# Another order of the 272 columns in the split matmuls of four stages

**Trace summary.** How to read it: one execution, slowest core, us unless ns; L and a number is a source line. 1 busy time by engine, 2 the same in 40 slices (tenths; PEclk the granted TensorE clock), 3 DMA queues, 4 the chain that set the end, 5 groups by cost and what they waited for, 6 DMA issues and landing times.

```text
span 1356.6 us, 24729 instructions
## 1 busy us (share of the span) xinstructions
PE 1350.0 (100%) x9873; PEld 1289.1 (95%) x9873; DVE 1010.7 (75%) x1613; ACT 709.1 (52%) x1167; POOL 295.4 (22%) x313
## 2 busy tenths in 40 slices
PE   9999999999999999999999999999999999999998
PEld 9999999999999888899999999999999999988886
DVE  6788766656987988778877876766557885898843
ACT  7565544434756555544444664544435565655543
POOL 1136000023152000132355744000023533120000
PEclk9999999999999999999999999999999999999999
DMA  8334665665443655565543455555554553566552
GB/s 279 125 125 158 191 192 185 190 186 162 136 157 126 214 190 194 170 197 181 163 134 125 155 186 158 185 174 171 170 172 150 183 161 121 172 199 189 189 184 77
DMA packets 220457, 229.72 MB, mean 169 GB/s; under 512 B 13664, under 2 KB 207704, under 8 KB 220344
## 3 DMA queue, kind: packets, MB, share of 16 engines
q1 hardware_dynamic: 219232, 226.24, 52.1%
q10 hardware_dynamic: 1112, 1.90, 0.6%
HBM read 226.80 MB, written 1.33 MB: 168 GB/s over the span
## 4 chain that ended last, share of the span: by engine, by line
PE 99%; DMA 0%; issue 0%; DVE 0%; ACT 0%; ACTq 0%; DVEq 0%
PE ps L591 28%; PE ps L589 21%; PE ps L590 20%; PE ps L586 8%; PE ps L584 6%; PE ps L1148 2%; PE ps L1147 2%; PE ps L1146 1%; PE ps L650 1%; PE ps L649 1%; PE ps L651 1%; PE ps L917 1%; PE ps L787 1%; PE ps L992 1%; PE ps L775 0%; PE ps L1080 0%
## 5 line engine op out<-in xcount | busy, mean ns | idle before, releaser
L1188 ACT ACTIVATE uh<-raw 128x1024 fp32r<-128x1024 f32 (+4 forms) x452 | 446.8, 999 | 441.4 <-PE ps L591 380.5
L1785 DVE TENSOR_TENSOR ul<-raw,uh 128x1024 fp32r<-128x1024 f32 (+3 forms) x448 | 529.8, 1190 | 132.7 <-PE ps L591 84.6
L591 PE MATMUL ps<-xx,ul 128*128 128x272 f32 (+1 forms) x2136 | 609.3, 285 | 0.0
L589 PE MATMUL ps<-xx,uh 128*128 128x272 f32 (+1 forms) x1448 | 422.8, 292 | 0.0
L590 PE MATMUL ps<-xx,uh 128*128 128x272 f32 (+1 forms) x1448 | 413.8, 286 | 0.0
L591 PEld LDWEIGHTS ps<-xx,ul 128*128 128x128 f32 x2136 | 401.3, 188 | 0.0
L589 PEld LDWEIGHTS ps<-xx,uh 128*128 128x128 f32 x1448 | 272.3, 188 | 3.0 <-issue 1.7
L590 PEld LDWEIGHTS ps<-xx,uh 128*128 128x128 f32 x1448 | 272.6, 188 | 0.8
L591 PE MATMUL ps<-aa,ul 128*128 128x272 f32 (+1 forms) x920 | 260.6, 283 | 0.0
L589 PE MATMUL ps<-aa,uh 128*128 128x272 f32 (+1 forms) x788 | 228.6, 290 | 0.0
L590 PE MATMUL ps<-aa,uh 128*128 128x272 f32 (+1 forms) x788 | 226.7, 288 | 0.0
(11 more groups left out here) (345 smaller groups left out, 1706.5 us busy)
## 6 DMA issues: line engine op xcount, KB each, us to landing
raw<-in_ffn_w SPq DMA_DIRECT2D x62, 1024.0 KB, 5.3
raw<-in_ffn_w_in SPq DMA_DIRECT2D x44, 1024.0 KB, 5.2
raw<-in_ret_w_in SPq DMA_DIRECT2D x24, 1024.0 KB, 5.1
raw<-in_ffn_w_out SPq DMA_DIRECT2D x16, 1024.0 KB, 5.6
raw<-in_gla_w_in SPq DMA_DIRECT2D x11, 1024.0 KB, 5.1
raw<-in_ret_w_o SPq DMA_DIRECT2D x8, 1024.0 KB, 5.2
raw<-in_dsa_w_in SPq DMA_DIRECT2D x7, 1024.0 KB, 5.6
raw<-in_ffn_w_out SPq DMA_DIRECT2D x8, 768.0 KB, 4.9
```

The costliest lines, as they stand in the source:

```text
L589: e.matmul(ps[:, 0:n1 - n0], hi[:, k, :], x.hi[:, k0 + j, n0:n1], start=first and j == 0, stop=False)
L591: i = e.matmul(ps[:, 0:n1 - n0], lo[:, k, :], jh[k0 + j] if x.joined else x.hi[:, k0 + j, n0:n1], start=False, stop=last and j == len(ks) - 1)
L1188: i = e.activation(unit_hi(u)[:, :, cols], a, ACT.Copy)
L1785: i = e.tensor_tensor(unit_lo(u)[:, :, cols], a, unit_hi(u)[:, :, cols].bitcast(F32), ALU.subtract)
```

**Timings so far.**

| what | value |
|---|---|
| median of the timed runs | 1358.15 us (two runs, both 1358.15) |
| span of the profiled execution | 1356.6 us |
| TensorE matmul (PE) busy | 1350.0 us, 9873 instructions |
| TensorE weight load (PEld) busy | 1289.1 us, 9873 instructions |
| VectorE (DVE) busy | 1010.7 us |
| ScalarE (ACT) busy | 709.1 us |
| GpSimd (POOL) busy | 295.4 us |
| DMA | 229.72 MB, mean 169 GB/s |

**Computes.**

```python
D_MODEL = 1024; SEQ = 256; N_META = 16; D_FF = 2816
h = concat([meta, x])                       # 272 x 1024
hn = rmsnorm(h, norm_mix[0])
h = h + gla_mixer(hn, ...)                  # proj = hn @ w_in (1024 x 3072)
...
def swiglu(h, w_in, w_out):
    gate, up = jnp.split(h @ w_in, 2, axis=-1)
    return (jax.nn.silu(gate) * up) @ w_out
...
def retention_mixer(hn, w_in, ...):         # first mixer of the second block
    proj = hn @ w_in                        # 1024 x 6144
```

**Patch.**

`Split` carries a `walk`, and for the inputs of stages 0, 1, 4 and 5 the three matmuls of a product give both operands, the tokens in SBUF and the columns in PSUM, as a view with more dimensions over the same 272 elements. Every element still meets its own PSUM column; only the order differs. With 68 the pairs of the first half and of the second half alternate; with -2 every second pair is visited, then the others; with 8 the visit goes from pair to pair at a distance of 16 columns, 17 pairs at a time; with -8 every second piece of eight columns is visited, then the others.

```diff
 class Split:
-    def __init__(self, pair, s_hi, s_lo, base=0, joined=False):
-        self.joined = joined
+    def __init__(self, pair, s_hi, s_lo, base=0, joined=False, walk=None):
+        self.joined, self.walk = joined, walk
...
         def norm_x(i):
-            return Split(xx, s_xh[i], s_xl[i], 0, i == 7)
+            return Split(xx, s_xh[i], s_xl[i], 0, i == 7, {0: 68, 1: -2, 4: 8, 5: -8}.get(i))
...
+            def walked(v, walk):
+                if walk is None:
+                    return v
+                if walk < 0:
+                    return v.rearrange("p (n c q) -> p c n q", c=2, q=-walk)
+                return v.rearrange("p (c n q) -> p n c q", n=walk, q=2)
...
                     else:
-                        e.matmul(ps[:, 0:n1 - n0], hi[:, k, :], x.hi[:, k0 + j, n0:n1], start=first and j == 0, stop=False)
-                        e.matmul(ps[:, 0:n1 - n0], hi[:, k, :], x.lo[:, k0 + j, n0:n1], start=False, stop=False)
-                    i = e.matmul(ps[:, 0:n1 - n0], lo[:, k, :], jh[k0 + j] if x.joined else x.hi[:, k0 + j, n0:n1],
+                        to = walked(ps[:, 0:n1 - n0], x.walk)
+                        e.matmul(to, hi[:, k, :], walked(x.hi[:, k0 + j, n0:n1], x.walk), start=first and j == 0,
+                                 stop=False)
+                        e.matmul(to, hi[:, k, :], walked(x.lo[:, k0 + j, n0:n1], x.walk), start=False, stop=False)
+                    i = e.matmul(walked(ps[:, 0:n1 - n0], x.walk), lo[:, k, :],
+                                 jh[k0 + j] if x.joined else walked(x.hi[:, k0 + j, n0:n1], x.walk),
                                  start=False, stop=last and j == len(ks) - 1)
```

**Forecast.** The prediction took TensorE to bound the kernel where the change acts, with no matmul, weight load or wait removed. Its sum was 1358 + 0, giving 1358 us, range 1353 to 1420.

**After the run.** Run time went up by 20.6%.

The changed kernel takes 1637.85 us (1637.67 to 1638.03) against 1358.15 us: a ratio of 1.2057, 95% interval 1.2035 to 1.2079. It is slower by a fifth, and the forecast of no change was wrong.

A forecast was written before the change was run, and what follows sets the result against it.

The forecast's parts named there:

- the forecast of no change: Whole kernel: 1358 + 0 us, since each pair was expected to stream as before; within 2% had chance 0.68.
- TensorE bounds these stages: Changed stages: TensorE is busy all 1356.6 us of the span, so a column that takes longer lengthens the time directly.
- three windows that the forecast read: Profile windows in the changed stages: TensorE has no idle time worth naming, granted clock 1.00.
- each pair streams as before: Reordered matmuls, 3840 in all: neighbouring fp32 columns stay together in read operand and PSUM, so 0 us is added.
- The strongest way to the other side: Three pair orders, 2784 matmuls: reads stream at half rate, 0.12 us more each, 333 us; slower by over 2% 0.29.
- About 0.01 us of a matmul does not depend on columns: Each matmul: some 0.01 us does not grow with columns; a gain would need it to shrink, and order offers nothing.

**Why the prediction was wrong.**

**The main cause: TensorE reads the moving operand (the tokens, which stream past the loaded weights) from SBUF as if in aligned pieces of 16 bytes, and a visit to one takes about as long as four fp32 columns, even if only two are used.** With the changed order on the read side alone the kernel took 1637.81 us, as with the whole change (1637.85); with it on the PSUM side alone 1358.79 us, as before. A row of 272 columns read as 136 separate pairs needs 136 visits, the time of 544 columns: its distance from start to start was 242 ns where every second pair was read and 235 ns where pairs lay 16 columns apart, against 125 ns in plain order. The one cheaper case is a second visit to the same 16 bytes after a single other visit, treated below.

Step by step:

- *TensorE bounds these stages, so a dearer column lengthens the time directly.* Right. The chain stayed 99% TensorE, and the four stages' extra distances, 29.1 + 124.4 + 126.0 - 0.7 = 278.8 us, are nearly the 279.6 us by which the span grew. Two of the three windows that the forecast read also held other work; the changed products by themselves stood at 125 ns before in every stage, so its reading holds.
- *All four orders keep two neighbouring fp32 columns together in SBUF and in PSUM, so each pair streams as before.* This step failed. It is true of PSUM and false of SBUF. The forecast put one condition, pairs, on both memories; no row of the kernel before had an operand in jumping pairs. Pieces of four columns, in place of pairs, gave 125 and 123 ns in two jumping orders. With the operand's buffer moved by 8 bytes, so that each four lay across two aligned 16-byte pieces, the same orders took 243 and 242 ns. In that kernel the 34 pieces of eight in a row, which then need three visits each instead of two, took 180 ns, where 102 visits of four columns give an estimate of 182.
- *The strongest way to the other side: the three pair orders, 2784 matmuls, stream at half rate, +333 us and about 1690 us.* The mechanism was right, and none of the loss was hidden. Its chance of about three in ten was too low, the range ended at 1420 us, far below the time that this rival gave, and one term was mis-sized. Two orders, 2208 matmuls, stream at half rate and bring 250 us. The third, pairs of two halves in turns, went from 125 to 175 ns and not to 242, so its 576 matmuls bring 29 us. It returns to the second half of each 16 bytes after one other visit. With the halves of two rows 1280 bytes apart in turns, which return in the same way, it was again 177 ns; with two such rows in turns but only the first pair of each 16 bytes read, so that nothing was visited twice, 259 ns.
- *About 0.01 us of a matmul does not depend on columns, and order offers nothing there.* Nothing contradicted it: the order in pieces of eight stood at 123 ns against 125.

The page of the profile could not tell this; the forecast leaned on the pair as the unit. The Trainium skill, Advanced Engine Details and Errata, section SBUF Cachelines, gives SBUF lines of 16 bytes and asks for at least two hits on a line to absorb the access latency. The line of 16 bytes agrees with the shifted buffer here (125 to 243 ns for fours). If a hit is one fp32 column, two hits were not enough for the moving operand: pairs gave two columns per visit and cost 242 ns; fours gave 125 ns.

The same page, section PSUM Cachelines, says both that any non-contiguous pattern slows matmuls significantly and that every two consecutive elements should be contiguous. The first does not hold here: with pairs jumping on the PSUM side alone all four stages stood at 125 ns. The second is not contradicted; single columns were not tried.

Two rivals fell. Contention with transfers is not it: the slowest stretches had the lowest DMA share (0.31 to 0.33 against 0.57 in the stage with pieces of eight). The number of dimensions, of jumps or of short inner runs is not it either: the same views on the PSUM side cost nothing, and fours in the same order went from 125 to 243 ns by a shift of 8 bytes alone.

What stays open: how bytes are held for the second visit was inferred from 175 and 177 ns and not measured by itself; why alternating rows take 259 ns and eight eighths in turns 251 rather than 242, why pairs 16 columns apart take 235 ns while shifted fours in such an order take 242, and why fours of two halves in turns take 130 ns and not 125, was not tried. Visits that use a single column were not tried either.

**What to carry to other kernels.**

Before a moving operand is read in another order, count the visits to aligned 16 bytes, not the elements: at four fp32 columns a visit, a matmul's pace stays as it is (125 and 123 ns), and at two it halves (242 and 235), unless the other two are read after a single other visit (175). A reorder that needs pairs is better put on the PSUM side, which took it for nothing. The alignment of the buffer belongs to the count: a shift of 8 bytes left plain order at 126 ns and made fours that jump twice as dear (243 ns).

**What the runs showed that was not expected.**

- Pairs written to PSUM in jumping orders cost nothing measurable: 1358.79 us against 1358.31 us on the same chip.
- The plain order hardly cares about a shift of 8 bytes: 126 against 125 ns.
- Two reads of the same 16 bytes share something if one other visit lies between (175 and 177 ns), and hardly any longer if three do (237 ns).
- While every second pair was read, the granted clock was 0.51 for 3.4 us, and the distances from start to start stayed at 240 to 250 ns.
